# Hybrid decoder step: the sample group's window caches read in strips of four requests, each 1 MB set by one transfer

## The edit

The stage is written anew. A half's 13 tiles are cut into 7 sets, six of two tiles and one of one (`cache_sets`); a set holds its tiles for all four requests of the half, and one transfer (line 779 of the changed kernel) fetches it: 128 partitions x 4 requests x 512 floats, 1 MB. The sets go into the ring's three slots, and SP waits for each only until the projection of `va` has used the slot. All keys of both halves come before all values. There are 28 transfers in place of 64, of the same bytes.

Matmuls of one set run over the requests inside the loop over head pairs or tiles, so that successive ones write different strips. The values swap operands: 32 columns of the probabilities are stationary, 256 columns of the values move, and the result is 32 x 256, a row for each position and head. It is scaled by 1/Z, turned, and the heads' own blocks are copied out; the probabilities themselves are no longer scaled. Turned tiles go through three banks, copied out by ACT and DVE in turns. DVE's bias and maximum and ACT's exponential of half 0 are put among the keys of half 1, those of half 1 among the values of half 0.

The diff, cut (the `attend` functions lose their "sw" branches, semaphores are renamed, the order of tiles in `Ts` changes):

```diff
...
-    SAMPLE_KEYS = [P, 512, 1024]
-    WINW = sum(SAMPLE_KEYS) + 3 * NEWK
-    sm = [("sw", h) for h in range(2)]
-    sm += [("sx", h) for h in range(2)]
+    CTILES = 13
+    OLDK = CTILES * P
+    WINW = OLDK + 3 * NEWK
+    cache_sets = [(1, 0), (1, 2), (2, 0), (2, 2), (2, 4), (2, 6), (0, 0)]
+    CS = len(cache_sets)
+    turn_list = [("k", 0, i, b) for i in range(CS) for b in range(4)]
+    for i in range(CS):
+        turn_list += [("k", 1, i, b) for b in range(4)]
+        if i == 3:
+            turn_list += [("p", 0, j) for j in range(4)]
+    turn_list += [("p", 1, j) for j in range(4)] + [("o", 0), ("o", 1)]
+    turn_at = {t: n for n, t in enumerate(turn_list)}
+    sm = [("sx", h) for h in range(2)]
...
-        KVC = 1280
-        OLDK = sum(SAMPLE_KEYS)
-        kvw = cut(RX, 0, 3, KVC)
-        ktw = cut(RX, 3 * KVC, 2, 512)
-        pS = cut(RX, 3 * KVC + 1024, WINW)
+        raw = cut(RR, 0, 3, 4, 512)
+        ktw = cut(RX, 0, 2, 4, 512)
+        PTc = [PTs, cut(RX, 0, 4, 512)]
+        pS = cut(RX, 4096, WINW)
+        osw = cut(RX, 6528, GW)
...
+        set_list = [(hf, "k", i) for hf in range(2) for i in range(CS)] + [(hf, "v", i) for hf in range(2) for i in range(CS)]
+        set_at = {s: n for n, s in enumerate(set_list)}
+
+        def set_tiles(i):
+            return [CTILES - 1] if cache_sets[i][0] == 0 else [2 * i, 2 * i + 1]
+
+        def set_landed(eng, n):
+            eng.wait_ge(s_kv[n % 3], 16 * (n // 3 + 1))
+
+        def set_free(eng, n):
+            hf, kv, i = set_list[n]
+            if kv == "k":
+                eng.wait_ge(s_ct, turn_at[("k", hf, i, 3)] + 1)
             else:
-                eng.wait_ge(s_kx[n % 2], 16 * ((n - NWC) // 2 + 1))
-
-        def chunk_tiles(c):
-
-            if c[0] == "sx":
-                return [(0, 0), (1, 1)]
-            if c[4] == 0:
-                return [(r, r) for r in range(5)]
-            return [(r, 5 + 4 * (c[4] - 1) + r) for r in range(4)]
+                eng.wait_ge(s_cv, CS * hf + i + 1)
...
+        def tile_evacuate(eng, copy, n):
+            t = turn_list[n]
+            src = bank(4 + n % 3)
+            eng.wait_ge(s_ct, n + 1)
+            if t[0] == "k":
+                m = CS * t[1] + t[2]
+                if m >= 2:
+                    eng.wait_ge(s_cm, m - 1)
+                w = 2 * P * len(set_tiles(t[2]))
+                last = copy(ktw[:, m % 2, t[3], 0:w], src[:, 0:w])
+            else:
+                _, hf, j = t
+                w = 512 if j < 3 else P
+                last = copy(PTc[hf][:, j, 0:w], src[:, 0:w])
+                if j == 3:
+                    last = copy(PTc[hf][0:NEWK, j, P:512], src[0:NEWK, P:512])
+            last.then_inc(s_ce[n % 2], 1)
...
-            sp.wait_ge(s_nv, turn_base[("va", 2)] + 5)
-            sp.wait_ge(s_kout[0], 2 * 32)
-            sp.wait_ge(s_kout[1], 32)
-            for n, (_, hf, kv, b, part) in enumerate(wchunks):
+            for n, (hf, kv, i) in enumerate(set_list):
                 if n >= 3:
-                    chunk_free(sp, n - 3)
-                q = 4 * hf + b
-                if part == 0:
-                    sp.dma_start(kvw[:, n % 3, 0:GW],
-                                 win_cache[kv][0, q].rearrange("k h d -> k (h d)")).then_inc(s_kv[n % 3], 16)
-                    sp.dma_start(kvw[:, n % 3, GW:5 * GW],
-                                 win_cache[2 + kv][0, q].rearrange("(p r) h d -> p (r h d)", r=4)).then_inc(s_kv[n % 3], 16)
+                    set_free(sp, n - 3)
                 else:
-                    r0 = 4 * (part - 1)
-                    src = win_cache[4 + kv][0, q].rearrange("(p r) h d -> p r (h d)", r=16)[:, r0:r0 + 4, :]
-                    sp.dma_start(kvw[:, n % 3, 0:4 * GW].rearrange("p (r f) -> p r f", r=4), src).then_inc(s_kv[n % 3], 32)
+                    sp.wait_ge(s_lin, slot_end[("va", n)])
+                g, r0 = cache_sets[i]
+                cache = win_cache[2 * g + (kv == "v")][0, 4 * hf:4 * hf + 4]
+                if g == 0:
+                    src, w = cache.rearrange("b k h d -> k b (h d)"), GW
+                else:
+                    src = cache.rearrange("b (p r) h d -> p b (r h d)", r=4 ** g)[:, :, r0 * GW:(r0 + 2) * GW]
+                    w = 2 * GW
+                sp.dma_start(raw[:, n % 3, :, 0:w], src).then_inc(s_kv[n % 3], 16)
...
-            sp.wait_ge(s_oe, 2)
+            sp.wait_ge(s_ct, turn_at[("p", 1, 3)] + 1)
...
+            sp.wait_ge(s_cv, 2 * CS)
...
+            def cache_turn(n):
+                t = turn_list[n]
+                if n >= 3:
+                    tile_in_sbuf(pe, n - 3)
+                at = 512 * (4 + n % 3)
+                if t[0] == "k":
+                    _, hf, i, b = t
+                    m = set_at[(hf, "k", i)]
+                    if b == 0:
+                        set_landed(pe, m)
+                    tiles = len(set_tiles(i))
+                    for x in range(tiles):
+                        for pair in range(2):
+                            o = at + (pair * tiles + x) * P
+                            last = pe.transpose(psum[:, o:o + P], raw[:, m % 3, b, x * GW + pair * P:x * GW + (pair + 1) * P],
+                                                ident[:, :])
...
+            def cache_scores(hf, i):
+                m, g = CS * hf + i, cache_sets[i][0]
+                tiles = set_tiles(i)
+                w = P * len(tiles)
+                for b in (2, 3):
+                    tile_in_sbuf(pe, turn_at[("k", hf, i, b)])
+                if hf and i == 0:
+                    pe.wait_ge(s_cr, hf)
+                for pair in range(2):
+                    for b in range(4):
+                        last = pe.matmul(psum[32 * b:32 * b + 32, tiles[0] * P:tiles[0] * P + w],
+                                         qblk[:, 2 * g + pair, 4 * hf + b, :], ktw[:, m % 2, b, pair * w:(pair + 1) * w],
+                                         start=(pair == 0), stop=(pair == 1), skip_group_check=True)
+                last.then_inc(s_cm, 1)
...
+            def cache_values(hf, i):
+                m = set_at[(hf, "v", i)]
+                set_landed(pe, m)
+                if i == 0:
+                    for j in (2, 3):
+                        tile_in_sbuf(pe, turn_at[("p", hf, j)])
+                o = bank(3 if hf else 7)[:, 0:GW]
+                for x, k in enumerate(set_tiles(i)):
+                    for b in range(4):
+                        last = pe.matmul(o[32 * b:32 * b + 32, :], PTc[hf][:, k // 4, (k % 4) * P + 32 * b:(k % 4) * P + 32 * b + 32],
+                                         raw[:, m % 3, b, x * GW:(x + 1) * GW], start=(k == 0), stop=False,
+                                         skip_group_check=True)
+                last.then_inc(s_cv, 1)
...
+            def caches():
+                for hf in range(2):
+                    for i in range(CS):
+                        for b in range(4):
+                            cache_turn(turn_at[("k", hf, i, b)])
+                        if i:
+                            cache_scores(hf, i - 1)
+                        if hf and i == 3:
+                            for j in range(4):
+                                cache_turn(turn_at[("p", 0, j)])
+                    cache_scores(hf, CS - 1)
+                for hf in range(2):
+                    for i in range(CS):
+                        cache_values(hf, i)
+                        if hf == 0 and i == 3:
+                            for j in range(4):
+                                cache_turn(turn_at[("p", 1, j)])
+                        if hf and i == 1:
+                            cache_turn(turn_at[("o", 0)])
+                cache_turn(turn_at[("o", 1)])
+                pe.wait_ge(s_cd, 2)
...
-            attend(("sw",))
-            pe.wait_ge(s_Sr, 2)
+            caches()
...
+                exps = {turn_at[("k", 1, 1, 0)]: 0, turn_at[("p", 1, 0)]: 1}
+                for n, t in enumerate(turn_list):
+                    if n in exps:
+                        hf = exps[n]
+                        act.wait_ge(s_cn, hf + 1)
+                        nc.scalar.activation(pS, pS, ACT.Exp, bias=cst[:, hf, 0:1], scale=-1.0,
+                                             accum_out=cst[:, hf, 1:2]).then_inc(s_cp, 1)
+                    if t[0] != "o" and n % 2 == 0:
+                        tile_evacuate(act, nc.scalar.copy, n)
+
...
+            def cache_biased(hf):
+                if hf:
+                    dve.wait_ge(s_ct, turn_at[("p", hf - 1, 3)] + 1)
+                dve.wait_ge(s_cS, hf + 1)
+                new = TsN[:, hf, :, :].rearrange("p g n -> p (g n)")
+                for x, (a, b, t) in enumerate(((0, OLDK, Ts), (OLDK, WINW, new))):
+                    last = nc.vector.tensor_tensor_reduce(out=pS[:, a:b], in0=psum[:, a:b], in1=t, scale=-1.0, scalar=-LOW,
+                                                          op0=ALU.add, op1=ALU.min, accum_out=cmx[:, hf, x:x + 1])
```

(71 more changed lines are left out.)

78 lines of the change are left out of this document (51 added, 27 removed).

## The computation

```python
DSW_GROUPS = ((128, 1), (512, 4), (2048, 16))        # window, dilation
for g, ((window, dil), (k_ext, v_ext, off), bias) in enumerate(zip(DSW_GROUPS, groups, biases)):
    s = jnp.einsum('bqhd,bqmhd->bhqm', qg, kg) * scale + bias
    p = jnp.exp(s - lse)
    outs.append(jnp.einsum('bhqm,bqmhd->bqhd', p, vg))
o = sum(softmax(lses) * outs)
```

## Where the time went without the edit

| | us |
|---|---|
| median of 3 runs | 3122.71 (3115.8 to 3123.75) |
| profiled execution, its own time | 3124.93 |
| its span | 3123.2 |
| PE busy | 2871.9 (92%) |
| PE weight load busy | 2074.3 (66%) |
| DVE, ACT, POOL busy | 944.7, 618.9, 128.4 |
| mean granted TensorE clock | 0.912 of 2.4 GHz |

### Its profile

The page is one execution under the profiler, slowest core; times in us unless marked ns, Lnnn a source line. Parts: engine busy times, 40 slices in busy tenths (PEclk is TensorE's granted clock), DMA queues, the critical chain, the costliest instruction groups (busy, mean ns, idle before and its releaser), DMA issues.

```text
span 3123.2 us, 33426 instructions
## 1 busy us (share of the span) xinstructions
PE 2871.9 (92%) x13560; PEld 2074.3 (66%) x13560; DVE 944.7 (30%) x1760; ACT 618.9 (20%) x1072; POOL 128.4 (4%) x243
## 2 busy tenths in 40 slices
PE   4999899999998888888999999889799999999994
PEld 3666587966664334433466666566499999999993
DVE  2200100132004455554310110214353444434442
ACT  2000112121003333433200000212221111121112
POOL 5000000022000000000000000000000000000000
PEclk9999877579998898998999999985899999999996
DMA  5565434210115333444111111120011101111001
GB/s 141 200 220 175 138 117 125 73 46 1 41 60 156 109 108 109 123 123 132 55 51 51 51 44 41 34 78 17 27 41 41 55 27 55 41 41 55 27 1 57
DMA packets 116186, 240.99 MB, mean 77 GB/s; under 512 B 9545, under 2 KB 63458, under 8 KB 115266
## 3 DMA queue, kind: packets, MB, share of 16 engines
q1 hardware_dynamic: 108530, 179.34, 18.7%
q10 hardware_dynamic: 1792, 43.65, 4.1%
q0 software_dynamic: 5712, 15.87, 1.6%
HBM read 225.54 MB, written 59.28 MB: 91 GB/s over the span
## 4 chain that ended last, share of the span: by engine, by line
PE 77%; DVE 7%; PEld 4%; issue 3%; SPq 3%; ACT 3%; DMA 2%; POOL 0%; PEldq 0%; DVEq 0%; ACTq 0%; POOLq 0%
PE psum L984 30%; PE psum L995 7%; PE psum L999 7%; PE psum L997 7%; PE psum L1395 3%; PE psum L1025 2%; PE psum L1194 2%; PE psum L1404 2%; PE psum L1419 2%; PE psum L1340 2%; DMA RQ<-in_cache_sb_k 2%; PEld psum L1194 2%; PEld psum L1104 1%; SPq L762 1%; PE psum L1234 1%
## 5 line engine op out<-in xcount | busy, mean ns | idle before, releaser
L984 PE MATMUL psum<-RH,RR 128*128 128x364 f32 (+1 forms) x2304 | 710.2, 470 | 15.2 <-DVE RH L1862 11.1
L984 PEld LDWEIGHTS psum<-RH,RR 128*128 128x128 f32 x2304 | 438.4, 191 | 278.7 <-issue 18.1
L1868 DVE TENSOR_TENSOR RX<-psum,RX 128x728 f32<-128x728 f32 (+1 forms) x288 | 193.7, 719 | 266.2 <-PE psum L999 136.1
L995 PE MATMUL psum<-hTH,wH 128*128 128x364 f32 (+1 forms) x768 | 170.8, 331 | 16.0 <-DVE hTL L1858 16.0
L995 PE MATMUL psum<-hidH,wH 128*128 128x364 f32 (+1 forms) x768 | 170.9, 331 | 5.2 <-DVE RX L1868 5.2
L997 PE MATMUL psum<-hTL,wH 128*128 128x364 f32 (+1 forms) x768 | 170.2, 330 | 0.0
L999 PE MATMUL psum<-hTH,wL 128*128 128x364 f32 (+1 forms) x768 | 170.0, 330 | 0.0
L997 PE MATMUL psum<-hidL,wH 128*128 128x364 f32 (+1 forms) x768 | 169.2, 329 | 0.0
L999 PE MATMUL psum<-hidH,wL 128*128 128x364 f32 (+1 forms) x768 | 169.2, 329 | 0.0
L995 PEld LDWEIGHTS psum<-hTH,wH 128*128 128x128 f32 x768 | 133.7, 189 | 17.7 <-issue 14.1
L995 PEld LDWEIGHTS psum<-hidH,wH 128*128 128x128 f32 x768 | 132.4, 188 | 9.7 <-DVE RX L1868 9.7
(11 more groups left out here) (247 smaller groups left out, 3264.2 us busy)
## 6 DMA issues: line engine op xcount, KB each, us to landing
RQ<-in_cache_sb_k SPq DMA_DIRECT2D x128, 256.0 KB, 3.0
RQ<-in_cache_sb_v SPq DMA_DIRECT2D x128, 256.0 KB, 3.0
RR<-in_w_in SPq DMA_DIRECT2D x23, 1024.0 KB, 5.6
RR<-in_w_up SPq DMA_DIRECT2D x16, 1024.0 KB, 5.4
RR<-in_w_down SPq DMA_DIRECT2D x16, 1024.0 KB, 4.9
out<-in_cache_win_k ACTq DMA_DIRECT2D x8, 2040.0 KB, 9.9
out<-in_cache_win_v ACTq DMA_DIRECT2D x8, 2040.0 KB, 16.2
RX<-in_cache_win_k SPq DMA_DIRECT2D x24, 512.0 KB, 3.6
```

Of the source, the lines that this page charges most:

```text
L984: last = pe.matmul(out, w, rhs[:, k, a:b], start=(k == 0), stop=(k == len(lhs) - 1))
L995: pe.matmul(out, wh, rhs_high[:, k, a:b], start=(k == 0), stop=False)
L1868: last = nc.vector.tensor_tensor(fold(x), p, fold(x), ALU.add)
```

## Forecast, written ahead of the run

The prediction took PE, 77% of the chain of waits, as the bound, with value matmuls limited by half-clock weight loads. The stage falls from 228.7 to 93.5 us: 3124.9 - 135.2 = 2989.7, given as 2990, range 2974 to 3036.

## Measured

The edit saved 4.7% of the run time.

| | before | after |
|---|---|---|
| median, us | 3123.23 (4 runs, 3115.8 to 3127.23) | 2976.10 (4 runs, 2973.88 to 2981.19) |
| span of the profiled execution | 3123.2 | 2976.4 |
| PE, PEld busy | 2871.9, 2074.3 | 2731.3, 1933.4 |
| DVE, ACT busy | 944.7, 618.9 | 960.6, 603.6 |
| mean granted clock | 0.912 | 0.927 |

The ratio after to before is 0.9534, 95% interval 0.9511 to 0.9556: 147 us less. The forecast was 2990, its range 2974 to 3036. Executions of the changed kernel lie between 2973.6 and 2981.2 us in all its runs, so a single run can't tell differences of a few us.

The account below looks back on a forecast made before the run.

Parts of the forecast that it names:

- Start: Start of the stage: first three sets land under the last projections, PE starts at 365.1 us, gain 5.2 us.
- Keys: Key part of the stage: PE bound, 3.2 us per full set, 48.7 us with new keys, turning and stalls.
- less than PE's 48.7: Key transfers: 10 MB behind the first three sets need 35 us and some, less than PE's 48.7 us.
- Values: Value part of the stage: 3.5 us of transfer a set; last byte arrives 87.5 us into the stage.
- Bound by the transfers: Values: 3.5 us of transfer a set against 1.9 of passes; half 1's softmax and turning hide under 45 us of loads.
- The tail: Behind the last value byte: last passes, new values, scaling, transposes, copies and hops at half clock, 6.0 us.
- The favourable variant of A: Whole kernel: the main forecast with 2.8 us a set and no stalls, 2976 us; main forecast's chance 0.73.
- Strips side by side: Stage's small matmuls: four strips cost about one; a set's 16 score passes of 256 columns take 0.95 us.
- Rival B: Keys run at 1.2 GHz because transposes with short bursts don't hold the clock: 83 us, total 3024; chance 0.12.
- Rival C: Cache transfers don't overlap, each landing 5.6 us (half ones 3.6) behind the one before: stage 140, total 3036; chance 0.10.
- Rival D: Strips run one by one in keys and values, 16 passes 3.2 us at full clock: total 3061; chance 0.02.
- Rival E: Memory serves four requests of one cache badly, second and third caches: 10.5 us a set, total 3146; chance 0.02.

Follow-up runs that it names:

- experiment 2: Changed kernel with the old operand roles in the values (128 x 128 of values stationary, 16 probability columns moving): 3034.09 us, stage 153.8.
- Experiments 1: Changed kernel with the request as outer loop in scores and values, so successive passes stay in one strip: 2974.29 us, stage 87.4.
- experiment 5: Changed kernel with each request's scores placed right behind that request's transposes of the next set: 3014.03 us, stage 122.1.
- Experiment 7: Changed kernel where SP waits until the previous set has landed, so only one transfer is under way: 3031.55 us, stage 140.4.
- experiment 6: Changed kernel with SP's three old waits put back before the first cache load, so no set is fetched under the projections: 2981.42 us.
- experiment 8: Changed kernel with each half's probabilities turned right behind its keys, leaving the softmax in the open: 2986.86 us, stage 98.1.

## Review

### Why the prediction was right, point by point

- **The bound before** was read rightly: value matmuls that were weight loads at half clock, and strips used one at a time. The forecast had the values' part fall from 111 to 44.8 us, by 66. Taking the swap back costs 66 (experiment 2). That the two agree so closely is partly luck: each end came out some 4 us lower, 107.5 in experiment 2 and 40.3 after the change.
- **Start.** The prediction took 365.1 us for the end of the last turned rows. The trace has one more short copy behind it, and the rows are in SBUF at 365.5 in both kernels. The gain at the start was 4.6 us for 5.2.
- **Keys**, forecast 48.7 us: 365.8 to 412.9, 47.2, and this comes of several misses that offset each other. A set took 2.92 us for 3.2, as no gaps at the change of kind are on the path (1.92 and 1.00 follow without a break): 3.4 less over twelve. New keys were 1.4 for 2.2, the stall behind DVE's and ACT's long instructions 1.8 for 2.6. Against it stand 2.5 us of wait for the fourth set, which the step "less than PE's 48.7" had ruled out (it took 8.1 us to land), and 1.3 us because the first transposes run at half clock until 368.
- **Values**, forecast 44.8 us: 412.9 to 453.2, 40.3. The first value set was issued 40.7 us into the stage, forecast 40.0. The step that was mis-sized is the 3.5 us for a set. It came from the earlier trace rows, the mean of mixed loads, where the earlier trace rows had 379 GB/s. From the issue to the last byte at 446.3 it is 40.5 us; less the 2 us of latency that is 3.0 for a set, with stretches of 387 to 392 GB/s, 2.7 us a set, beyond the bound of 2.8.
- **"Bound by the transfers"** holds for the values with one exception, which the prediction did not have. It let the turning of half 1's probabilities hide under the loads. The 16 transposes take 3.6 us at half clock (from 422.5), PE frees no slot meanwhile, and from 426 to 428 the DMA share is 0.09.
- **The tail**, forecast 6.0 us, ran from 446.4 to 453.2, 6.8.
- **Stage**: 87.7 us from the last turned rows, or 88.1 from the prediction's own start, for 93.5. The saving in it is 140.6 for 135.2, an error of 4%. The rest of the distance from 2990 to 2976 is scatter between executions and outside the stage: the sweep's 5.5 us, 0.7 in the other parts, and 2 us between the profile and the median.
- **The favourable variant of A** is given as 2976, the time that was measured. Its own terms, 13 x 0.7 us and 2.6 us of stalls, lead to 2978, so this agreement is no success of the sum.
- **Strips side by side** were read rightly from the earlier trace rows. But the reason given with the change, that successive passes write different strips, is not what counts. Experiments 1 and 5 show that sets of four requests are what matters, and the order inside nothing.
- **Rival B** fell: the clock is 1.00 through the keys from 369 on, of which the transposes are 1.92 of 2.92 us. The Trainium skill says in "TensorE: Matmul & The Clock Gate", Part 4, that the full clock doesn't engage for transposes. The trace disagrees: at the start of the stage the granted clock rises from 0.50 to 1.00 while PE runs nothing but transposes.
- **Rival C** fell: 1.04 of DMA share, not 0.6. Experiment 7 shows what it would have cost.
- **Rival D** fell: 16 passes over four strips take 1.00 us, not 3.2, and experiment 5 shows that this is the strips' doing. **Rival E** fell: 387 GB/s with requests 2 MB apart. The Trainium skill's figures for the row pitch ("DMA: Bandwidth & Descriptors", Latency and other measured facts) have no counterpart here.
- **Windows**: forecast nothing, 351.3 and 351.8 us to the sweep.

The parts taken back one at a time cost 66 us (operands), 35 (strips, in the keys alone), 11 (softmax) and 7 (early loads), 119 of 141. They overlap and don't add up exactly; the remainder, with copies by two engines through three banks in it, was not taken apart.

### What to carry to other kernels

Where a matmul moves few columns, compare the weight load with the move and swap the operands if the output can live with it. Put small matmuls of several strips together, with no full-width instruction between; that takes a loop order over the larger loop (here a set that spans four requests), not inside it. Once PE is cheap, count the transfers under way: three slots against one transfer at a time is 53 us here, a fourth slot (and a fifth for one set) 6, and one transfer of 1 MB against four of 256 KB nothing that the times show.

### What the runs showed that I had not expected

- Sixteen passes of 256 columns over four strips take 1.00 us (four interleaved) or 1.02 us (four in a row per strip), at clock 1.00. Four passes of one strip alone take 0.98.
- The same kind of transfer, 1 MB in runs of 2 KB, moves at 286 to 302 GB/s at a DMA share of 0.88 to 0.93 in the keys, where PE, ACT and DVE are busy, and at 387 to 392 GB/s at 1.04 to 1.05 in the values. Per unit of share that is some 325 against 370. Where transfers come mostly one at a time, keys and values are nearer: 308 and 307 before, 315 and 331 in experiment 6. That speaks for pauses between transfers rather than for the other engines' traffic, but no run here settles it.
- Transposes alone can bring the full clock: it rises from 0.50 to 1.00 between 368 and 369 us of the changed kernel, among 32 transposes in a row.
- A wait of 4.6 us on PE costs 2.8 us more through the clock: the 48 transposes behind it take 8.5 us in place of 5.8 (experiment 8). The same 3.65 us for 16 follow the 6.07 us of wait in experiment 6.
